# Gated layers: rows stationary in the first products, results turned afterwards

### Which function is being tuned?

```python
FFN_HIDDEN = -(-8 * D_MODEL // (3 * 256)) * 256      # 2816

def rms_norm(x, g):
    xf = x.astype(jnp.float32)
    y = xf * lax.rsqrt(jnp.mean(xf * xf, axis=-1, keepdims=True) + NORM_EPS)
    return (y * g.astype(jnp.float32)).astype(x.dtype)

def swiglu(h, w_gate_up, w_down):
    gate, up = jnp.split(h @ w_gate_up, 2, axis=-1)
    return (jax.nn.silu(gate) * up) @ w_down
```

### Which lines change?

The gate and up products go through `gemm`, as all other layers do: 128 rows stationary, 512 columns of weights moving, so that gate and up of one half of the rows lie side by side in a bank. ScalarE's Silu reads the gate half from the bank and takes the factor of each row as its scale; VectorE multiplies by the up half, and the result is turned by four transposes for each block, one chunk later, and split from the bank. The spread factors R are dropped. At the first layer chunk 92 is cut by pieces, and the rows are split ahead of the cut of chunk 93.

```diff
     def gated(f, tag, first):
-        gemm_t(first, tag)
+        x, ready = normed(tag)
+        gemm(first, x, ready)
         turn_normed(tag, 1)
-        gemm_t(first + 1, tag)
-        ps = take(spare(), "R", f)
-        for h in range(2):
-            w.wait_ge(*after("spread", f, h))
-            t = e.matmul(ps[:, half(h)], m.cst("one"), m.dg[f][:, half(h)], start=True, stop=True)
-        t.then_inc(*summed(("on", "R", f)))
-        for c in range(first + 2, first + 22):
-            gemm_t(c, tag)
+        for c in range(first + 1, first + 22):
+            gemm(c, x, ready)
+            if c == first + 3:
+                turn_gated(f, 0)
+            elif c > first + 3 and (c - first) % 2 == 0:
+                turn_gated(f, (c - first) // 2 - 1)
         for c in range(first + 22, first + 34):
             gemm(c, pieces(m.UT[f]), lambda k, h: after("off", "u", f, k // 2))
+            if c == first + 22:
+                turn_gated(f, 10)
...
+    def turn_gated(f, b):
+        for h in range(2):
+            w.wait_ge(*after("product", f, b, h))
+        turn(("u", f, b), [m.u[f][:, b % 2, h * 256 + k * 128:h * 256 + k * 128 + 128] for k in range(2) for h in range(2)])
```

ScalarE:

```diff
     split(("no", 1, 1), m.HT[0][:, 4:8, half(1)])
+    cut_by_piece(92)
+    split_normed("f1", 0)
+    cut(93)
     squares_of_x("nwo", 0)
-    cut(92)
-    cut(93)
-    split_normed("f1", 0)
     squares_of_x("nwo", 1)
...
-            act(m.e1[f][:, p, :], m.e1[f][:, p, :], ACT.Silu).then_inc(*out(("silu", f, b)))
+            act(m.e1[f][:, b % 2, h * 256:(h + 1) * 256], bank(name, b, h)[:, 0:256], ACT.Silu, scale=r[:, h:h + 1]).then_inc(
+                *out(("silu", f, b, h)))
...
         for b in range(2, 11):
-            cut(first + 2 * b + 2)
-            cut(first + 2 * b + 3)
-            silu(b)
+            silu(b, 0)
+            cut(first + 2 * b + 4)
+            silu(b, 1)
+            cut(first + 2 * b + 5)
+            split_u(b)
```

VectorE:

```diff
-    cut(92)
+    cut_by_piece(92)
+    split_normed("f1", 0)
     cut(93)
-    split_normed("f1", 0)
     add_and_gain("nwo", 1, "f1", G_FF0, lambda b, h: ("no", b, h))
...
-            tt(m.e1[f][:, p, :].rearrange(halves, f=2), bank(name, b, 0)[:, :].rearrange(halves, f=2), bm(m.R[f][:], 2),
-               ALU.mult).then_inc(*out(("off", name, b, 0), ("scaled", f, b)))
...
-            tt(m.u[f][:, p, :], m.e1[f][:, p, :], bank(name, b, 1)[:, :], ALU.mult).then_inc(*out(("off", name, b, 1)))
+            tt(m.u[f][:, b % 2, hs], m.e1[f][:, b % 2, hs], bank(name, b, h)[:, 256:512], ALU.mult).then_inc(
+                *out(("off", name, b, h), ("product", f, b, h)))
+        def split_u(b):
+            oh, ol = (x[:, 2 * b:2 * b + 2, :].rearrange("p k t -> p (k t)") for x in m.UT[f])
+            w.wait_ge(*after("hi of", "u", f, b))
+            tt(ol, bank("u", f, b), oh.bitcast(F32), ALU.subtract).then_inc(*rests(("off", "u", f, b)))
...
         for b in range(2, 11):
-            cut(first + 2 * b + 2)
-            cut(first + 2 * b + 3)
-            unit(b)
+            product(b, 0)
+            cut(first + 2 * b + 4)
+            product(b, 1)
+            cut(first + 2 * b + 5)
+            split_u(b)
```

More of the change, by code:

```diff
@@ L305, in block_one, with ffn @@
         self.late = self.far(ctx, [128, NCOL - LATE0])
-        self.UT, self.u, self.e1, self.R, self.dg = {}, {}, {}, {}, {}
-        self.ffn(0, 32, False)
-    def ffn(self, f, kt, swiglu):
+        self.UT, self.u, self.e1 = {}, {}, {}
+        self.ffn(0, 32)
+    def ffn(self, f, kt):
         sb, F = self.sb, ExitStack()
@@ L313, in ffn @@
         self.e1[f] = sb(F, [128, 2, 512])
-        if swiglu:
-            self.R[f], self.dg[f] = sb(F, [128, T]), sb(F, [128, T])
         F.close()
@@ L350, in block_two @@
         N.close()
-        self.ffn(1, 22, True)
+        self.ffn(1, 22)
         A = ExitStack()
@@ L369, in block_two @@
         A.close()
-        self.ffn(2, 22, True)
+        self.ffn(2, 22)
     def chunk(self, c):
@@ L1554, in scalar_program, with silu @@
     split(("no", 1, 1), m.HT[0][:, 4:8, half(1)])
+    cut_by_piece(92)
+    split_normed("f1", 0)
+    cut(93)
     squares_of_x("nwo", 0)
-    cut(92)
-    cut(93)
-    split_normed("f1", 0)
     squares_of_x("nwo", 1)
     def gated(f, tag, first):
[L1564 to L1568, removed]
-            act(m.e1[f][:, p, :], m.e1[f][:, p, :], ACT.Silu).then_inc(*out(("silu", f, b)))
-            w.wait_ge(*after("off", name, b, 1))
-            copy(m.UT[f][0][:, 2 * b:2 * b + 2, :].rearrange("p k t -> p (k t)"), m.u[f][:, p, :]).then_inc(
+        name, r = ("gu0", "gu1")[f - 1], m.cols("rms", ("nwo", "mwo")[f - 1], n=2)
+        def silu(b, h):
+            w.wait_ge(*after("rms", ("nwo", "mwo")[f - 1]))
+            w.wait_ge(*after("on", name, b, h))
+            if b >= 2:
+                w.wait_ge(*after("product", f, b - 2, h))
+            act(m.e1[f][:, b % 2, h * 256:(h + 1) * 256], bank(name, b, h)[:, 0:256], ACT.Silu, scale=r[:, h:h + 1]).then_inc(
+                *out(("silu", f, b, h)))
+        def split_u(b):
+            w.wait_ge(*after("on", "u", f, b))
+            copy(m.UT[f][0][:, 2 * b:2 * b + 2, :].rearrange("p k t -> p (k t)"), bank("u", f, b)).then_inc(
                 *rounded(("hi of", "u", f, b)))
@@ L1576, in gated @@
         cut(first + 3)
-        w.wait_ge(*after("on", "R", f))
-        copy(m.R[f][:], bank("R", f)[:, 0:T]).then_inc(*out(("off", "R", f)))
         cut(first + 4)
-        silu(0)
+        silu(0, 0)
         cut(first + 5)
-        silu(1)
-        for b in range(2, 11):
-            cut(first + 2 * b + 2)
-            cut(first + 2 * b + 3)
-            silu(b)
+        silu(0, 1)
+        silu(1, 0)
+        cut(first + 6)
+        silu(1, 1)
+        split_u(0)
+        cut(first + 7)
+        split_u(1)
+        for b in range(2, 11):
+            silu(b, 0)
[3 more added lines that the diff above has]
+            split_u(b)
     gated(1, "f1", 92)
-    for c in range(116, 122):
+    for c in range(118, 122):
         cut(c)
@@ L1690, in scalar_program @@
     gated(2, "f2", 141)
-    for c in range(165, 175):
+    for c in range(167, 175):
         cut(c)
@@ L2164, in gated, with product, split_u @@
         name = ("gu0", "gu1")[f - 1]
-        def unit(b):
-            p = b % 2
+        def product(b, h):
+            hs = slice(h * 256, (h + 1) * 256)
+            w.wait_ge(*after("silu", f, b, h))
             if b >= 2:
[L2169 to L2172, removed]
-            tt(m.e1[f][:, p, :].rearrange(halves, f=2), bank(name, b, 0)[:, :].rearrange(halves, f=2), bm(m.R[f][:], 2),
-               ALU.mult).then_inc(*out(("off", name, b, 0), ("scaled", f, b)))
[L2175 to L2178, removed]
-            tt(m.u[f][:, p, :], m.e1[f][:, p, :], bank(name, b, 1)[:, :], ALU.mult).then_inc(*out(("off", name, b, 1)))
-            rest_u(("u", f, b), f, p, 2 * b)
+                w.wait_ge(*after("on", "u", f, b - 2))
+            tt(m.u[f][:, b % 2, hs], m.e1[f][:, b % 2, hs], bank(name, b, h)[:, 256:512], ALU.mult).then_inc(
+                *out(("off", name, b, h), ("product", f, b, h)))
+        def split_u(b):
+            oh, ol = (x[:, 2 * b:2 * b + 2, :].rearrange("p k t -> p (k t)") for x in m.UT[f])
+            w.wait_ge(*after("hi of", "u", f, b))
+            tt(ol, bank("u", f, b), oh.bitcast(F32), ALU.subtract).then_inc(*rests(("off", "u", f, b)))
         cut(first + 2)
@@ L2185, in gated @@
         cut(first + 4)
-        unit(0)
+        product(0, 0)
         cut(first + 5)
-        unit(1)
-        for b in range(2, 11):
-            cut(first + 2 * b + 2)
-            cut(first + 2 * b + 3)
-            unit(b)
+        product(0, 1)
+        product(1, 0)
+        cut(first + 6)
+        product(1, 1)
+        split_u(0)
+        cut(first + 7)
+        split_u(1)
+        for b in range(2, 11):
+            product(b, 0)
[3 more added lines that the diff above has]
+            split_u(b)
     gated(1, "f1", 92)
-    for c in range(116, 122):
+    for c in range(118, 122):
         cut(c)
@@ L2312, in vector_program @@
     gated(2, "f2", 141)
-    for c in range(165, 171):
+    for c in range(167, 171):
         cut(c)
@@ L2520, in gpsimd_program @@
     cut(91)
-    def spread(f, tag):
-        for h in range(2):
-            times(("spread", f, h), m.dg[f][:, half(h)], m.ident, m.cols("rms", tag)[:, h:h + 1])
     rms("nwo")
-    w.wait_ge(*after("rms", "nwo"))
-    spread(1, "nwo")
     rms("dn0")
@@ L2615, in gpsimd_program @@
     rms("mwo")
-    w.wait_ge(*after("rms", "mwo"))
-    spread(2, "mwo")
 def sync_program(e, m, book, x_d, w_d, c_d, out_d):
```

### What did one profiled run look like?

The page is one execution under the profiler, slowest core; times in us unless marked ns, Lnnn a source line. Parts: engine busy times, 40 slices in busy tenths (PEclk is TensorE's granted clock), DMA queues, the critical chain, the costliest instruction groups (busy, mean ns, idle before and its releaser), DMA issues.

```text
span 1162.6 us, 16089 instructions
## 1 busy us (share of the span) xinstructions
PE 1127.7 (97%) x6875; PEld 991.2 (85%) x6875; DVE 632.7 (54%) x634; ACT 565.8 (49%) x848; POOL 200.4 (17%) x228
## 2 busy tenths in 40 slices
PE   6999999999999999999998999999999999999998
PEld 5777888887999988888787789999888779999987
DVE  5544554566555545566555456555456646655542
ACT  5687655444455434456553154444347635444431
POOL 1022201110231100132234210000007922000000
PEclk9999999999999999999997899999999999999999
DMA  9533444455654555642213044554544224554452
GB/s 347 204 126 109 145 145 145 145 181 181 219 185 158 212 182 187 205 145 109 76 73 109 1 182 180 184 182 181 172 150 149 109 109 181 182 182 181 182 172 82
DMA packets 28391, 184.46 MB, mean 159 GB/s; under 512 B 3472, under 2 KB 3856, under 8 KB 8080
## 3 DMA queue, kind: packets, MB, share of 16 engines
q1 hardware_dynamic: 26496, 177.52, 42.7%
q0 software_dynamic: 1824, 5.92, 1.5%
HBM read 182.38 MB, written 1.05 MB: 158 GB/s over the span
## 4 chain that ended last, share of the span: by engine, by line
PE 89%; DVE 4%; ACT 4%; POOL 1%; DMA 1%; issue 1%; SPq 0%; DVEq 0%; POOLq 0%; ACTq 0%
PE ps L570 15%; PE ps L573 15%; PE ps L572 15%; PE ps L601 10%; PE ps L603 10%; PE ps L602 10%; PE ps L550 4%; PE ps L682 3%; PE ps L662 3%; DVE t L1704 3%; ACT t L1166 2%; ACT t L1163 2%; PE ps L894 1%; POOL t L2334 1%; DMA t<-in_w 1%; DVE t L1858 1%
## 5 line engine op out<-in xcount | busy, mean ns | idle before, releaser
L1704 DVE TENSOR_TENSOR t<-t 128x2048 fp32r<-128x2048 f32 (+6 forms) x259 | 422.2, 1637 | 320.5 <-ACT t L1166 309.1
L1166 ACT ACTIVATE t<-t 128x2048 fp32r<-128x2048 f32 (+5 forms) x220 | 324.0, 1495 | 231.2 <-PE ps L573 129.0
L570 PE MATMUL ps<-t 128*128 128x512 f32 (+2 forms) x834 | 330.9, 397 | 5.1 <-DVE t L1704 3.4
L573 PE MATMUL ps<-t 128*128 128x512 f32 (+2 forms) x834 | 325.2, 390 | 0.0
L572 PE MATMUL ps<-t 128*128 128x512 f32 (+2 forms) x834 | 324.9, 390 | 0.0
L601 PE MATMUL ps<-t 128*128 128x256 f32 x960 | 272.8, 284 | 2.8 <-DVE t L1704 2.8
L603 PE MATMUL ps<-t 128*128 128x256 f32 x960 | 272.4, 284 | 0.0
L602 PE MATMUL ps<-t 128*128 128x256 f32 x960 | 272.3, 284 | 0.0
L2334 POOL TENSOR_TENSOR t<-t 128x32 f32<-128x32 f32 (+11 forms) x127 | 136.8, 1091 | 355.7 <-ACT t L1163 285.3
L570 PEld LDWEIGHTS ps<-t 128*128 128x128 f32 x834 | 158.1, 190 | 36.5 <-DVE t L1704 6.1
L601 PEld LDWEIGHTS ps<-t 128*128 128x128 f32 x960 | 185.1, 193 | 3.3 <-DVE t L1704 3.2
(11 more groups left out here) (100 smaller groups left out, 573.4 us busy)
## 6 DMA issues: line engine op xcount, KB each, us to landing
t<-in_w SPq DMA_DIRECT2D x158, 1024.0 KB, 4.8
t<-in_w SPq DMA_DIRECT2D x8, 512.0 KB, 3.3
t<-in_w SPq DMA_DIRECT2D x5, 768.0 KB, 4.4
t<-in_g POOLq DMA_DIRECT2D x6, 512.0 KB, 5.1
t<-in_w SPq DMA_DIRECT2D x2, 640.0 KB, 3.8
t<-in_x SPq DMA_DIRECT2D x4, 256.0 KB, 4.9
t<-in_mem POOLq DMA_DIRECT2D x1, 1024.0 KB, 9.9
out<-t SPq DMA_DIRECT2D x4, 256.0 KB, 4.0
```

The source lines that it names most:

```text
L570: e.matmul(o, sh, wh, start=k0 + j == 0, stop=False)
L573: t = e.matmul(o, sl, wh, start=False, stop=last and j == n - 1)
L1166: return e.activation(o, src, ACT.Copy, scale=scale)
L1704: return e.tensor_tensor(o, a, b, op)
```

### How long did it take before?

| what | value |
|---|---|
| median of three runs | 1166.09 us (1166.01 to 1166.97) |
| profiled execution, its time | 1164.4 us |
| profiled execution, its span | 1162.6 us |
| TensorE busy | 1127.7 us, 97% of the span |
| VectorE / ScalarE / GpSimd busy | 632.7 / 565.8 / 200.4 us |
| chain that ended last | TensorE 89%, VectorE 4%, ScalarE 4% |
| stretch 680 to 813 us (gate and up of the first gated layer) | TensorE busy 133.00, VectorE 75.94, ScalarE 60.35 us; granted clock 0.99; 182 GB/s |
| stretch 984 to 1095 us (most of the second) | TensorE busy 111.00, VectorE 63.35, ScalarE 50.74 us; granted clock 1.00; 182 GB/s |

### What did the forecast say?

TensorE was taken to bound the gated stages, busy without a gap; 4.8 us (products and turns) + 2.5 (wait) + 0.7 (low clock) = 8.0 us less gave 1158 us, between 1154 and 1163.5.

### What happened to the run time?

Faster: a run takes 0.77% less time than it did.

The kernel took 1157.44 us (median of four runs, 1156.54 to 1158.64) against 1166.33 us before; the ratio is 0.9923, with a 95% interval of 0.9909 to 0.9937. That is 8.9 us less. The profiled execution took 1156.58 us with a span of 1154.4 us, 8.2 us shorter than before.

The account below looks back on a forecast made before the run.

Parts of the forecast that it names:

- the products and their turns: Both gated layers: fewer products and no spread product, less the added turns, 2 x (7.0 + 0.4 - 5.0) = 4.8 us won.
- a wait: First gated stage: TensorE's 2.83 us wait for VectorE nearly all goes with the new order, 2.5 us won.
- a low clock behind it: Right after the first gated stage's wait: clock 0.99 over 133 us, about 1.3 us, half counted as going, 0.7 us.
- Halving the products: Gated layers: 1056 products of 256 columns (126.7 us) become 528 of 512 (119.7 us), saving 7.0 us a layer.
- Turns: Gated layers: eleven added turns of four squares a layer, 0.45 us each on TensorE, costing 5.0 us a layer.
- The dropped spread product: Gated layers: the spread product of R goes, saving some 0.4 us a layer by the time of a turn.
- The entry of the first layer: First gated stage: 2.5 us of the 2.83 us wait and half of a 1.3 us low clock go, 3.2 us.
- The strongest way to the other side: Gated stages: TensorE waits for VectorE at 22 turns, some 0.7 us each, 15 us, giving 1173 us; slower had 0.06.
- the margin: Steady state: a turn stands 5.5 us behind its last needed product, the work needs about 4.8 us; 0.7 us spare.

### Why was the prediction right?

The forecast was 1158 us, 8.0 us less than before: 4.8 us from the products and their turns, 2.5 us from a wait, 0.7 us from a low clock behind it. 1157.44 us were measured, 8.9 us less. Two causes make that up: half as many products, less the turns that they need, won about 2.15 us in each layer, 4.3 us in all, and the new order of cuts and splits at the entry of the first layer won 4.5 us. Both act on TensorE, which but for that wait runs without a gap in these stages. That the total came within 1 us owes something to luck: the first part came out 0.5 us under its forecast and the second 1.3 us over.

1. *Halving the products: forecast 7.0 us a layer, 14 us in all.* With each product of 512 columns given as two of 256, and all else kept, the kernel took 1169.58 us, 12 us more than the changed kernel, and a block of two chunks with its turn took 11.95 us in place of 11.36 us. That is 6.5 us a layer with the turns in place. Without the turns it is the forecast 7.0: the first layer, from the turn behind its first chunk to the turn in its down product, takes 157.65 us before, 0.44 us of which is the spread product (0.36 us and a longer next product), and 150.50 us with wide products and no turns, 6.7 us less, to which the first chunk adds 0.3. So each product saved is worth some 12 to 13 ns at these two widths; whether that share is the same at others was not tried. That the rows are stationary is worth nothing by itself: three products of 256 columns start every 0.36 us with either operand stationary. The Trainium skill, "TensorE: Matmul & The Clock Gate", section "Back-to-back issue gap", gives 2.5 ns above the columns' own time for an isolated product at the full clock, and about 131 ns for one of 512 columns in a sustained stream; this trace, with 120 ns at 256 columns and 227 ns at 512, agrees with neither, and the measurement decides.

2. *Turns: forecast 0.45 us each, 5.0 us a layer.* Without the 22 turns, and with the rotation of the two spare banks that the turns use kept as it was, the kernel took 1146.42 us, 11 us less than the changed kernel; in the trace the eleven turns of the first layer cost 5.30 us, 0.48 us each. Three quarters of what the width wins is thus spent on the turns. A turn that is read from rows has two parts, the time to the next product's start (0.35 us) and that product's longer run (0.48 in place of 0.39 us), and they miss only 0.03 us of it.

3. *The dropped spread product: forecast 0.4 us a layer.* It was 0.44 us. The three terms give 7.0 + 0.44 - 5.3 = 2.1 us a layer; the distances between the same turns in the two traces show 2.2 us in each (0.31 in the first chunk, and 1.85 and 1.89 behind it). The forecast of 2.4 us stood on the same terms; the turns were the one that it had too small.

4. *The entry of the first layer: forecast 2.5 us of the wait of 2.83 us, and half of a low clock of 1.3 us; 3.2 us in all.* This part was mis-sized. The new order, put alone into the kernel before, took 1161.16 us against 1166.11 us, 4.95 us less; in its trace the wait is gone and so is the low clock behind it, 4.54 us. I had counted half of the clock because nothing in one trace says whether it would move elsewhere. Where low clock lies does differ from one execution to the next, but over all runs the mean granted clock rose from 0.9866 to 0.9886 with the new order alone, which is about 2.3 us of the span. So counted, the entry is the largest single part of the gain: 4.54 us of the trace's 8.2, as much as the products of both layers together. The parts overlap, though, which the forecast's sum did not consider: the new products with the old order took 1159.76 us, 6.4 us less than before, and 6.4 and 4.95 us are more than the 8.9 us of both. The new products start with one half of the rows, which had shortened the wait to 2.14 us, and no low clock followed it.

5. *The strongest way to the other side: TensorE waits at each turn for VectorE, since the margin is 0.7 us.* It did not come about. The margin that was worked out beforehand is in the trace of the changed kernel, a little smaller. VectorE's timeline, its cut and the last product ahead of the turn at 717.06 us:

```profile
713.82 2.29 DVE L1720 TENSOR_TENSOR t<-t 128x2048 fp32r<-128x2048 f32 x1 [2.68 <-ACT t L1171]
716.03 0.41 DVE L1720 TENSOR_TENSOR t<-t,ps 128x256 f32<-128x256 f32 x1
```

The product ends at 716.44 us and the turn starts at 717.06 us, 0.62 us later, as at the eight turns behind it in this layer (0.61 to 0.62 us); no row of TensorE's timeline in the gated stages has a wait. Of the 4.8 us that the margin was taken from, only VectorE's cut stood in the rows shown; in this trace ScalarE's cut takes 1.92 us, VectorE's cut 2.29 us and the product of one half 0.41 us, 4.62 us together, while Silu runs beside VectorE's cut. What happens when the margin is used up was not tried.

### What carries over to other kernels?

Where an engine runs without a gap, a change of the shape of its instructions can be costed from the distances of starts in the rows, and here the sum came within 1 us of the 8.9 us measured, by two misses that partly cancel. A layout that needs a turn afterwards must win more than the turn costs (here 7.0 against 5.3 us a layer), and the order of two cuts at the entry of a stage was worth as much as what was left of that. Parts that act on the same wait do not add: 6.4 and 4.95 us alone, 8.9 us together. Before an experiment that leaves work out is believed, look where its time was lost: one that skips an odd number of takes from a rotation of two banks changes all that follows.

### What did the runs show of the hardware?

- A short wait can cost more than itself. Before, 2.83 us of waiting were followed by a granted clock of 0.59 over four microseconds, and cost 4.5 us in all. With the turns left out, and the two spare banks of all later turns thereby exchanged, a wait of 1.99 us was followed by a low clock (0.68 over the 16 us that hold both), and the last attention took 6.3 us more. With the old order put back into the changed kernel a wait of 2.14 us was followed by a clock of 1.00 and cost 2.4 us.
- The same wait does not always bring the low clock. Ahead of the gated layers, where the change alters no work of TensorE, each of the seven profiled kernels has a wait of 1.42 us. In four of them a low clock follows (0.57 to 0.69 in the lowest stretch of four microseconds between 656 and 664 us), in three a clock of 1.00. The first product behind it, kernel before and kernel after:

```profile
656.87 0.79 PE L570 MATMUL ps<-t 128*128 128x512 f32 x1 [1.42 <-DVE t L1704]
...
659.14 0.50 PE L568 MATMUL ps<-t 128*128 128x512 f32 x1 [1.42 <-DVE t L1720]
```

  So the length of a wait alone does not tell what its clock will cost, and one trace does not either; what does stays open.
- Four square turns in a row on fp32 data hold TensorE for 0.35 us and lengthen the next product of 512 columns by 0.09 us; without them a layer was 0.48 us shorter for each group of four.
